# The 128-row expert pass with the weights stationary: gate and up leave with the inner units on the partitions

## The chip, the core and the metric

The kernel runs on one core of a Trainium2 chip. The metric is the device time of one execution, in microseconds (us), as the median of several runs. Beside the timed runs there is one profiled execution; all rows below are from it.

## The reference, cut to what matters

The kernel computes one inference step of a decoder layer (attention, a gated delta rule, a mixer) for 1024 prompt rows and 8 sample rows. The change touches only the last large part, a mixture of 32 experts. Each row goes to two experts, and each expert is a gated network with 512 inner units:

```python
def block_ffn(args):
    xblk, e = args
    return (jax.nn.silu(xblk @ w_gate[e]) * (xblk @ w_up[e])) @ w_down[e]
```

Here `xblk` has rows of 1024 channels, `w_gate` and `w_up` are 1024 x 512 and `w_down` is 512 x 1024, all in float32.

## The kernel before

The stages run one after the other: norm, attention, decode attention, delta rule, its decode, mixer, routing, experts, combination. Between them all engines meet. Routing sorts the rows by expert into blocks. `stage_experts` then runs a loop over pairs of blocks; here the loop runs 16 times. Each turn of the loop, called a pass below, has a heavy block of 128 rows (`p` = 0) and a light one of 64 rows (`p` = 1). Each has its own three weight slots in SBUF (`wg`, `wu`, `wd`, views of `m.ring`, 2048 KB each).

TensorE computes out = stationary.T @ moving: the second argument of `nc.tensor.matmul` is loaded into the array (LDWEIGHTS, shown as PEld), the third streams through it (MATMUL, shown as PE). A float32 product is two such pairs of instructions; a transpose is one pair. In names of the profile, `out<-moving,stationary`, so `ex_ps_g<-ring,ex_xT` is the gate product with the rows `xT` stationary and the weights in the ring moving.

For the heavy block the order on TensorE is written out by hand: gate (line 2519), up (2523), turning of the first half of the next light block's rows (`turn_x(1, 0)`, line 2501), turning of the hidden rows (`turn_hid`, 2506), turning of the second half, and the down product (2535). The gate and the up product each have the rows in the array and move 512 columns of weights for each of the 8 channel groups. Their results have the rows on the partitions. ScalarE makes silu of the gate (2607), VectorE multiplies it with up into `hid` (2588), TensorE turns `hid` in four transposes into `h_ps`, VectorE copies that into `hidT` (2591), and only then can the down product start, which wants the inner units on the partitions. VectorE also moves the turned rows out of PSUM, in `copy_x` (2575).

The light block follows with the same steps; its gate and up product share the array, each with 64 columns of it. SyncE issues the weight loads of the next pass (2172): each waits until TensorE has finished with the slot. GpSimd gathers the rows (2473), ScalarE stores the results (2617).

Inner unit n of the expert is held as n = 4q + c: `hid[:, k::4]` takes every fourth column, and the rows of `w_down` lie on the partitions in the same order.

Two other places of the kernel load the array from strided data and are used below. In attention the tokens of head group 0 are contiguous, those of group 1 are taken at every fourth column of `hT`:

```python
def perm_tokens(hT, g, t, k):

    if g == 0:
        return hT[:, k, t * P:(t + 1) * P]
    if g == 1:
        s = 512 * (t % 2) + t // 2
        return hT[:, k, s:s + 4 * (P - 1) + 1:4]
    return hT[:, k, t:t + 8 * (P - 1) + 1:8]
```

They are the stationary operand of line 437, `nc.tensor.matmul(bank, perm_tokens(m.hT, g, t, k), weights[:, k, :], ...)`. Group 0 is worked on until about 291 us of the span, group 1 from there to about 539 us. And line 317 turns normalised rows with `hs[0:n, t % 2, k::KD]`, every eighth column, in the array.

Of the kernel before, what the change touches and what calls it, by code (L numbers as in the profile page):

```python
# [22 lines left out]
ALU = mybir.AluOpType  # L23
# [3 lines left out]
P = 128  # L27
D = 1024
KD = D // P
# [43 lines left out]
def bcast(ap, shape):  # L73
    return ap.to_broadcast(shape)
# [109 lines left out]
def semaphores(nc, m, stage, names):  # L184

    return {x: semaphore(nc, m, f"{stage}_{x}") for x in names.split()}
# [2221 lines left out]
def stage_experts(nc, m):  # L2408
# [3 lines left out]
    with ExitStack() as ctx:  # L2412
        def sb(name, shape, dt=F32):
            return ctx.enter_context(nc.sbuf_tensor("ex_" + name, shape, dt))[:]

        wg, wu = ([m.ring[:, 3 * p + i, :].rearrange("p (k n) -> p k n", k=KD) for p in range(2)] for i in range(2))
        wd = [m.ring[:, 3 * p + 2, :].rearrange("p (k n) -> p k n", k=4) for p in range(2)]
        x = sb("x", [P, 2, D])
        xT = sb("xT", [P, 2, KD, P])
        gated = sb("gated", [P, 512])  # L2420
        hid = sb("hid", [P, 512])
        hidT = sb("hidT", [P, 2, 4, P])
# [3 lines left out]
        g_ps, u_ps = (ctx.enter_context(nc.psum_tensor("ex_ps_" + n, [P, 512], F32))[:] for n in "gu")  # L2426
        h_ps = ctx.enter_context(nc.psum_tensor("ex_h_turned", [P, 4, P], F32))[:]
        y_ps = ctx.enter_context(nc.psum_tensor("ex_y_ps", [P, 2, 512], F32))[:]
        S = semaphores(nc, m, "ex", "gate_done up_done down_done x_turned xT_ready silu_done hid_ready hid_turned "
                       "hidT_ready y_copied column_ready fetch_next all_stored x_padded")  # L2430
# [5 lines left out]
        def pairs(kind):  # L2436
            return nc.values_load(m.n_pairs[0:1, 0:1], engines=(kind,), min_val=1, max_val=MAXH)
# [5 lines left out]
        with nc.Block() as block:  # L2443
# [50 lines left out]
            @block.tensor  # L2494
            def _(pe):
                n = pairs(CE.PE)

                def turn_x(p, half):
                    for c in range(4):
                        k = 4 * half + c  # L2500
                        mm = nc.tensor.transpose(x_ps[:, k, :], x[:, p, k::KD], m.ident)
                    mm.then_inc(S["x_turned"], 1)

                def turn_hid():
                    for k in range(4):
                        mm = nc.tensor.transpose(h_ps[:, k, :], hid[:, k::4], m.ident)
                    mm.then_inc(S["hid_turned"], 1)

                pe.wait_ge(S["x_padded"], 1)
                pe.wait_ge(x_landed[0], 16)  # L2510
                turn_x(0, 0)
                turn_x(0, 1)
                with pe.Fori(0, n) as i:
                    b = i * 2
                    pe.wait_ge(g_landed[0], i * 16 + 16)
                    pe.wait_ge(S["xT_ready"], b * 2 + 2)
                    pe.wait_ge(S["silu_done"], b + 1)
                    for k in range(KD):
                        mm = nc.tensor.matmul(g_ps, xT[:, 0, k, :], wg[0][:, k, :], start=(k == 0), stop=(k == KD - 1))  # L2519
                    mm.then_inc(S["gate_done"], 1)  # L2520
                    pe.wait_ge(u_landed[0], i * 16 + 16)
                    for k in range(KD):
                        mm = nc.tensor.matmul(u_ps, xT[:, 0, k, :], wu[0][:, k, :], start=(k == 0), stop=(k == KD - 1))  # L2523
                    mm.then_inc(S["up_done"], 1)
                    pe.wait_ge(x_landed[1], i * 16 + 16)
                    turn_x(1, 0)
                    pe.wait_ge(S["hid_ready"], b + 1)
                    turn_hid()
                    turn_x(1, 1)
                    pe.wait_ge(S["hidT_ready"], b + 1)  # L2530
                    pe.wait_ge(d_landed[0], i * 16 + 16)
                    pe.wait_ge(S["y_copied"], b * 2 + 1)
                    for half in range(2):
                        for k in range(4):
                            mm = nc.tensor.matmul(y_ps[:, half, :], hidT[:, 0, k, :],  # L2535
                                                  wd[0][:, k, 512 * half:512 * (half + 1)],
                                                  start=(k == 0), stop=(k == 3))
                        mm.then_inc(S["down_done"], 1)

                    b = i * 2 + 1  # L2540
                    pe.wait_ge(g_landed[1], i * 16 + 16)
                    pe.wait_ge(u_landed[1], i * 16 + 16)
                    pe.wait_ge(S["xT_ready"], b * 2 + 2)
                    pe.wait_ge(S["silu_done"], b + 1)
                    for k in range(KD):
                        for side, bank, w, sem in ((low, g_ps, wg[1], "gate_done"), (high, u_ps, wu[1], "up_done")):
                            mm = nc.tensor.matmul(bank[side, :], xT[:, 1, k, 0:LIGHT], w[:, k, :],  # L2547
                                                  start=(k == 0), stop=(k == KD - 1))
                            if k == KD - 1:
                                mm.then_inc(S[sem], 1)  # L2550
                    pe.wait_ge(x_landed[0], i * 16 + 32)
                    turn_x(0, 0)
                    pe.wait_ge(S["hid_ready"], b + 1)
                    turn_hid()
                    turn_x(0, 1)
                    pe.wait_ge(S["hidT_ready"], b + 1)
                    pe.wait_ge(d_landed[1], i * 16 + 16)
                    pe.wait_ge(S["y_copied"], b * 2 + 1)
                    for k in range(4):
                        for half, side in enumerate((low, high)):  # L2560
                            mm = nc.tensor.matmul(y_ps[side, half, :], hidT[:, 1, k, 0:LIGHT],
                                                  wd[1][:, k, 512 * half:512 * (half + 1)],
                                                  start=(k == 0), stop=(k == 3))
                            if k == 3:
                                mm.then_inc(S["down_done"], 1)

            @block.vector
            def _(dve):
                nc.vector.memset(x[high, 1, :], 0.0).then_inc(S["x_padded"], 1)
                n = pairs(CE.DVE)  # L2570

                def copy_x(p, half, turned):
                    k, r = slice(4 * half, 4 * half + 4), rows_of[p]
                    dve.wait_ge(S["x_turned"], turned)
                    nc.vector.tensor_tensor(xT[:, p, k, 0:r], x_ps[:, k, 0:r],  # L2575
                                            bcast(m.ln2[:, k].unsqueeze(2), [P, 4, r]), ALU.mult
                                            ).then_inc(S["xT_ready"], 1)

                copy_x(0, 0, 1)
                copy_x(0, 1, 2)  # L2580
                with dve.Fori(0, n) as i:
                    for p in range(2):
                        b = i * 2 + p
                        r = rows_of[p]
                        side = slice(0, P) if p == 0 else high
                        dve.wait_ge(S["up_done"], b + 3)
                        dve.wait_ge(S["silu_done"], b + 2)
                        nc.vector.tensor_tensor(hid[0:r], u_ps[side], gated[side], ALU.mult).then_inc(S["hid_ready"], 1)  # L2588
                        copy_x(1 - p, 0, b * 2 + 3)
                        dve.wait_ge(S["hid_turned"], b + 1)  # L2590
                        nc.vector.tensor_copy(hidT[:, p, :, 0:r], h_ps[:, :, 0:r]).then_inc(S["hidT_ready"], 1)  # L2591
                        copy_x(1 - p, 1, b * 2 + 4)

            @block.scalar
# [223 lines left out]
```

## Time and profile before

| | us |
|---|---|
| median of 3 runs | 3146.37 |
| lowest, highest | 3143.31, 3148.72 |
| profiled execution, its own time | 3138.79 |
| its span, first to last instruction | 3137.1 |

The profiled execution is 7.6 us under the median. Its span is 1.7 us less than its own time. "Busy" of an engine is time in which it shows an instruction; TensorE's clock is given as the share of full speed that was granted, 1.00 being 2.4 GHz and 0.50 being 1.2 GHz. Instructions of one line that follow each other are merged in a timeline: the row then has the start of the first, the time to the end of the last, and a count.

### The profile page before, as it was taken

The numbers are of one execution on the slowest core, as the hardware profiler recorded it, in microseconds if no ns is written. First come the engines' busy times: TensorE is split into PE (matmuls) and PEld (weight loads), VectorE is DVE, ScalarE is ACT, GpSimd is POOL, SyncE is SP. The second block draws the span as 40 slices with busy tenths as digits, with TensorE's granted clock in tenths as the row PEclk, the third lists the DMA queues.
The fourth block names the chain that finished last, engine by engine and source line by source line (L and its number), as shares of the span: only waits on it lengthen the run. The fifth ranks groups of instructions, "written<-read, shape, count | busy, mean of one in ns | idle before, by whom it ended". The sixth has DMA issues, their size and how long they took to land. (4 is left out here: it accounts for less than half of the span.)

```text
span 3137.1 us, 33349 instructions
## 1 busy us (share of the span) xinstructions
PE 2847.1 (91%) x12984; PEld 1945.4 (62%) x12984; DVE 897.9 (29%) x1773; ACT 627.4 (20%) x1392; POOL 500.3 (16%) x519
## 2 busy tenths in 40 slices
PE   7999999998389999999999888999999499999993
PEld 4555776775167777777777776888855244444441
DVE  3332222222713333433433432212111411111113
ACT  2221212121013332323323332112000011111110
POOL 2112112112222222322312210000000000000002
PEclk9999999999679999999999969999999699999997
DMA  6002002100601101101100135662031399999995
GB/s 221 11 8 98 14 24 62 37 31 32 241 1 28 28 1 29 28 1 29 29 4 25 29 137 166 215 209 89 21 111 55 124 414 405 374 380 380 382 383 219
DMA packets 162033, 397.80 MB, mean 127 GB/s; under 512 B 11131, under 2 KB 102523, under 8 KB 149567
## 3 DMA queue, kind: packets, MB, share of 16 engines
q1 hardware_dynamic: 151662, 361.58, 31.5%
q0 software_dynamic: 6176, 21.83, 1.9%
q10 hardware_dynamic: 4064, 12.59, 1.0%
q8 instruction: 90, 1.47, 0.2%
q14 instruction: 41, 0.34, 0.0%
HBM read 323.02 MB, written 73.14 MB: 126 GB/s over the span
## 5 line engine op out<-in xcount | busy, mean ns | idle before, releaser
L437 PE MATMUL at_p<-ring,hT 128*128 128x512 f32 x1152 | 535.1, 612 | 5.2 <-DMA ring<-in_w_in 5.2
L1000 PE MATMUL dn_p<-hT,ring 128*128 128x344 f32 x1536 | 483.6, 460 | 14.5 <-DVE dn_nq L1395 12.0
L437 PEld LDWEIGHTS at_p<-ring,hT 128*128 128x128 f32 x1152 | 303.9, 273 | 164.2 <-issue 80.0
L1000 PEld LDWEIGHTS dn_p<-hT,ring 128*128 128x128 f32 x1536 | 282.1, 193 | 137.3 <-DVE dn_nq L1395 13.5
L1876 PE MATMUL mx_prod<-hT,ring 128*128 128x256 f32 (+1 forms) x1024 | 233.2, 381 | 2.9 <-PEq L2676 2.9
L1876 PEld LDWEIGHTS mx_prod<-hT,ring 128*128 128x128 f32 x1024 | 194.4, 190 | 31.1 <-issue 3.1
L2588 DVE TENSOR_TENSOR ex_hid<-ex_ps_u,ex_gated 128x512 f32<-128x512 f32 (+1 forms) x32 | 22.2, 692 | 507.6 <-PE ex_ps_u L2523 272.9
L1570 POOL TENSOR_TENSOR ring<-ring,dn_level 128x512 f32<-128x512 f32 x96 | 127.2, 1342 | 148.3 <-DVE ring L1414 80.3
L574 DVE COPY oBT<-at_p 128x256 f32<-128x256 f32 (+1 forms) x96 | 52.4, 546 | 285.0 <-PE at_p L487 284.7
L1552 POOL TENSOR_SCALAR ring<-ring,conv_w 128x1024 f32<-128x1024 f32 x24 | 71.9, 2998 | 363.0 <-ACT ring L1219 363.0
L1876 PE MATMUL mx_prod<-oBT,ring 128*128 128x256 f32 (+1 forms) x512 | 118.2, 384 | 12.2 <-DMA ring<-in_w_out_b 12.2
L2535 PE MATMUL ex_y_ps<-ring,ex_hidT 128*128 128x512 f32 x256 | 114.1, 598 | 6.6 <-DVE ex_hidT L2591 6.6
L1374 DVE SCALAR_TENSOR_TENSOR ring<-ring,conv_w 128x1024 f32<-128x1024 f32 x72 | 98.5, 1369 | 65.0 <-POOL ring L1552 64.5
L2519 PE MATMUL ex_ps_g<-ring,ex_xT 128*128 128x512 f32 x256 | 115.8, 606 | 0.9 <-DVE ex_xT L2575 0.9
L1876 PEld LDWEIGHTS mx_prod<-oBT,ring 128*128 128x128 f32 x512 | 98.3, 192 | 27.1 <-DMA ring<-in_w_out_b 12.6
L2547 PE MATMUL ex_ps_u<-ring,ex_xT 128*64 128x512 f32 x256 | 113.3, 595 | 0.0
L2547 PE MATMUL ex_ps_g<-ring,ex_xT 128*64 128x512 f32 x256 | 113.3, 595 | 0.0
L2523 PE MATMUL ex_ps_u<-ring,ex_xT 128*128 128x512 f32 x256 | 112.5, 592 | 0.0
L503 PEld LDWEIGHTS at_p<-at_kv,oBT 128*128 128x128 f32 x560 | 79.1, 197 | 47.2 <-issue 27.0
L2614 ACT ACTIVATE ex_y<-ex_y_ps 128x512 f32<-128x512 f32 (+1 forms) x64 | 38.1, 595 | 338.8 <-PE ex_y_ps L2535 244.5
L1484 DVE TENSOR_TENSOR dn_Tt<-dn_Tt,dn_x 128x512 f32<-128x512 f32 x96 | 66.0, 688 | 125.9 <-PE dn_x L1125 125.9
L1117 PE MATMUL dn_x<-ring 128*128 128x128 f32 x768 | 96.1, 277 | 5.0 <-issue 4.2
(427 smaller groups left out, 3860.6 us busy)
## 6 DMA issues: line engine op xcount, KB each, us to landing
ring<-in_w_e_gate SPq DMA_DIRECT2D x32, 2048.0 KB, 12.0
ring<-in_w_e_up SPq DMA_DIRECT2D x32, 2048.0 KB, 15.6
ring<-in_w_e_down SPq DMA_DIRECT2D x32, 2048.0 KB, 14.3
y_scratch<-tails SPq DMA_DIRECT2D x16, 2048.0 KB, 8.2
ring<-in_w_in SPq DMA_DIRECT2D x13, 2048.0 KB, 14.1
ring<-in_w_in SPq DMA_DIRECT2D x32, 512.0 KB, 6.7
ring<-in_cache_swa_kv SPq DMA_DIRECT2D x6, 2048.0 KB, 13.5
mx_w_a<-in_w_out_a SPq DMA_DIRECT2D x32, 256.0 KB, 2.8
```

What stands on the lines that cost most here:

```text
L437: mm = nc.tensor.matmul(bank, perm_tokens(m.hT, g, t, k), weights[:, k, :], start=(k == 0), stop=(k == KD - 1))
L503: mm = nc.tensor.matmul(po[:, c:c + E], pT[:, hp % 2, h, blk * P:(blk + 1) * P], kv[:, (n - 1 + blk) % 3, 1, c:c + E], start=(blk == blks[ ...
L1000: mm = nc.tensor.matmul(bankp[j][:, 0:C3], weights[:, k, WPOS[part], :], m.hT[:, k, j * C3:(j + 1) * C3], start=(k == 0), stop=(k == KD - 1))
L1117: mm = nc.tensor.matmul(x[u][:, c, :], Us[:, 4 * u + c, :], T[:, 4 * u + c, :], start=True, stop=True)
L1374: ins = nc.vector.scalar_tensor_tensor(out=conv[:, 0:SEQ], in0=raw[:, tap:tap + SEQ], scalar=m.conv_w[:, cw, tap:tap + 1], in1=conv[:, 0:SEQ],
L1552: nc.gpsimd.tensor_scalar(conv[:, 0:SEQ], raw[:, 0:SEQ], m.conv_w[:, cw, 0:1], None, ALU.mult).then_inc(S["tap0"], 1)
L1570: nc.gpsimd.tensor_tensor(half(Us, u), half(U_, u), bcast(level[:, 1 + lev, :].unsqueeze(1), [P, 4, P]), ALU.mult).then_inc(S["Us_ready"], 1)
L1876: mm = nc.tensor.matmul(prod[:, 3 * (n % 2) + i, 0:width], w[:, k, cols], src[:, k, start:start + width], start=(k == 0), stop=(k == KD - 1))
L2519: mm = nc.tensor.matmul(g_ps, xT[:, 0, k, :], wg[0][:, k, :], start=(k == 0), stop=(k == KD - 1))
L2523: mm = nc.tensor.matmul(u_ps, xT[:, 0, k, :], wu[0][:, k, :], start=(k == 0), stop=(k == KD - 1))
L2535: mm = nc.tensor.matmul(y_ps[:, half, :], hidT[:, 0, k, :], wd[0][:, k, 512 * half:512 * (half + 1)], start=(k == 0), stop=(k == 3))
L2547: mm = nc.tensor.matmul(bank[side, :], xT[:, 1, k, 0:LIGHT], w[:, k, :], start=(k == 0), stop=(k == KD - 1))
```

## The change

Gate and up of the heavy block swap their operands. A slice of 128 weight columns, every fourth one from c on, is loaded into the array, and the 128 rows move through it. Each product is now 4 slices by 8 channel groups of 128 x 128 x 128 where it was 8 of 128 x 128 x 512. The results have the inner units on the partitions, four groups of 128 rows beside each other in the same PSUM bank. VectorE's product of up and silu is written straight into `hidT[:, 0]`, so the four transposes of `hid` and the copy out of `h_ps` are left out for this block, and TensorE waits once in place of twice. The light block is as before; the semaphores `hid_ready` and `hid_turned` now count it alone.

```diff
-                    for k in range(KD):
-                        mm = nc.tensor.matmul(g_ps, xT[:, 0, k, :], wg[0][:, k, :], start=(k == 0), stop=(k == KD - 1))
+                    for c in range(4):
+                        for k in range(KD):
+                            mm = nc.tensor.matmul(g_ps[:, c * P:(c + 1) * P], wg[0][:, k, c::4], xT[:, 0, k, :],
+                                                  start=(k == 0), stop=(k == KD - 1))
                     mm.then_inc(S["gate_done"], 1)
                     pe.wait_ge(u_landed[0], i * 16 + 16)
-                    for k in range(KD):
-                        mm = nc.tensor.matmul(u_ps, xT[:, 0, k, :], wu[0][:, k, :], start=(k == 0), stop=(k == KD - 1))
+                    for c in range(4):
+                        for k in range(KD):
+                            mm = nc.tensor.matmul(u_ps[:, c * P:(c + 1) * P], wu[0][:, k, c::4], xT[:, 0, k, :],
+                                                  start=(k == 0), stop=(k == KD - 1))
                     mm.then_inc(S["up_done"], 1)
                     pe.wait_ge(x_landed[1], i * 16 + 16)
                     turn_x(1, 0)
-                    pe.wait_ge(S["hid_ready"], b + 1)
-                    turn_hid()
                     turn_x(1, 1)
...
-                    pe.wait_ge(S["hid_ready"], b + 1)
+                    pe.wait_ge(S["hid_ready"], i + 1)
                     turn_hid()
...
-                        nc.vector.tensor_tensor(hid[0:r], u_ps[side], gated[side], ALU.mult).then_inc(S["hid_ready"], 1)
-                        copy_x(1 - p, 0, b * 2 + 3)
-                        dve.wait_ge(S["hid_turned"], b + 1)
-                        nc.vector.tensor_copy(hidT[:, p, :, 0:r], h_ps[:, :, 0:r]).then_inc(S["hidT_ready"], 1)
+                        if p == 0:
+                            nc.vector.tensor_tensor(hidT[:, 0].rearrange("p c r -> p (c r)"), u_ps, gated, ALU.mult
+                                                    ).then_inc(S["hidT_ready"], 1)
+                            copy_x(1, 0, b * 2 + 3)
+                        else:
+                            nc.vector.tensor_tensor(hid[0:r], u_ps[side], gated[side], ALU.mult
+                                                    ).then_inc(S["hid_ready"], 1)
+                            copy_x(0, 0, b * 2 + 3)
+                            dve.wait_ge(S["hid_turned"], i + 1)
+                            nc.vector.tensor_copy(hidT[:, 1, :, 0:r], h_ps[:, :, 0:r]).then_inc(S["hidT_ready"], 1)
                         copy_x(1 - p, 1, b * 2 + 4)
```

## Rows read from the trace of the kernel before

**Rows 1.** Windows: stretch, busy us per engine, granted clock, DMA share, GB/s.
```profile
2493.78:3096.00 602.22, 566.86 (x1928) 248.35 (x1928) 74.09 (x130) 76.31 (x111) 36.18 (x64) 0.99 0.93 369
...
2699.88:2736.91 37.03, 35.20 (x121) 15.39 (x121) 4.55 (x9) 4.85 (x7) 2.26 (x4) 1.00 0.98 388
```
**Rows 2.** Waits in the experts' stage: total us, times, longest us.
```profile
PE ex_h_turned L2506 <- DVE ex_hid L2588: 20.2, 32, 0.8
...
PE ex_x_turned L2501 <- DMA ex_x<-h_scratch,ex_column: 7.5, 1, 7.5
PE ex_y_ps L2535 <- DVE ex_hidT L2591: 6.6, 16, 0.4
```
**Rows 3.** Waits of SyncE's queue in that stage: total us, times, longest us.
```profile
SPq L2172 <- PE ex_ps_u L2523: 94.4, 15, 6.3
...
SPq L2172 <- PE ex_ps_g L2519: 84.5, 15, 5.7
```
**Rows 4.** Timeline of one heavy block: start us, us, engine, line, operation.
```profile
2720.42 7.13 PE L2519 MATMUL ex_ps_g<-ring,ex_xT 128*128 128x512 f32 x16
...
2727.39 7.03 PE L2523 MATMUL ex_ps_u<-ring,ex_xT 128*128 128x512 f32 x16
...
2734.26 0.60 PE L2501 MATMUL ex_x_turned<-ident,ex_x 128*128 128x128 f32 x4
...
2734.55 0.69 DVE L2588 TENSOR_TENSOR ex_hid<-ex_ps_u,ex_gated 128x512 f32<-128x512 f32 x1 [17.13 <-PE ex_ps_u L2523]
...
2735.30 0.75 PE L2506 MATMUL ex_h_turned<-ident,ex_hid 128*128 128x128 f32 x4 [0.44 <-DVE ex_hid L2588]
...
2736.08 0.69 DVE L2591 COPY ex_hidT<-ex_h_turned 128x512 f32<-128x512 f32 x1 [0.51 <-PE ex_h_turned L2506]
...
2736.91 7.13 PE L2535 MATMUL ex_y_ps<-ring,ex_hidT 128*128 128x512 f32 x16 [0.41 <-DVE ex_hidT L2591]
```
**Rows 5.** Timeline, gate of the first pass and of the second.
```profile
2496.63 3.62 PE L2519 MATMUL ex_ps_g<-ring,ex_xT 128*128 128x512 f32 x4 [0.87 <-DVE ex_xT L2575]
...
2535.32 1.13 PE L2519 MATMUL ex_ps_g<-ring,ex_xT 128*128 128x512 f32 x2
```
**Rows 6.** Line 1117, 128x128 float32 products, contiguous: timeline of loads, durations ns (min/median/max).
```profile
1106.14 1.87 PEld L1117 LDWEIGHTS dn_x<-ring 128*128 128x128 f32 x16
...
L1117 PE MATMUL dn_x<-ring x16: 275/275/275, 1106.3 to 1107.9; 128*128 128x128 f32 x16
```
**Rows 7.** Loads of line 437, contiguous, then every fourth column: durations ns (min/median/max).
```profile
L437 PEld LDWEIGHTS at_p<-ring,hT x12: 186/190/190, 101.6 to 106.0; 128*128 128x128 f32 x12
...
L437 PEld LDWEIGHTS at_p<-ring,hT x12: 307/308/330, 402.8 to 407.3; 128*128 128x128 f32 x12
```
**Rows 8.** Timeline, first two loads of such a group, contiguous, then every fourth column.
```profile
101.58 0.30 PEld L437 LDWEIGHTS at_p<-ring,hT 128*128 128x128 f32 x2
...
402.76 0.54 PEld L437 LDWEIGHTS at_p<-ring,hT 128*128 128x128 f32 x2
```
**Rows 9.** Windows over loads at every fourth column while DMA is busy, at both clocks.
```profile
290.90:294.40 3.50, 3.50 (x6) 1.59 (x6) 0.00 (x0) 0.60 (x1) 0.00 (x0) 0.50 1.05 394
295.20:298.00 2.80, 2.80 (x8) 2.08 (x7) 0.00 (x0) 0.00 (x0) 0.00 (x0) 1.00 1.05 386
```
**Rows 10.** Timeline, single loads at half clock: every fourth column, then contiguous.
```profile
291.98 0.34 PEld L437 LDWEIGHTS at_p<-ring,hT 128*128 128x128 f32 x1 [0.50 <-issue]
...
2497.64 0.34 PEld L2519 LDWEIGHTS ex_ps_g<-ring,ex_xT 128*128 128x128 f32 x1 [0.52 <-issue]
```
**Rows 11.** Timeline, eight loads at every eighth column for transposes.
```profile
14.07 0.97 PEld L317 LDWEIGHTS n_hps<-ident,n_h 128*128 128x128 f32 x8 [1.15 <-DVE n_h L301]
```
**Rows 12.** Windows over the end of the delta rule: busy, granted clock.
```profile
1790.00:1800.00 10.00, 6.72 (x36) 4.62 (x35) 3.05 (x10) 2.84 (x8) 0.00 (x0) 1.00 0.00 1
1800.00:1810.00 10.00, 8.85 (x28) 6.53 (x28) 2.97 (x9) 1.57 (x5) 0.00 (x0) 0.51 0.00 0
```

## The prediction, made blind

> **What bounds the kernel now.** I read the windows first. In a pass of the experts' loop TensorE is busy for 35.2 of 37.03 us at full clock, while VectorE and ScalarE are under 5 us; DMA is nearly full too, 0.98 [rows 1]. Two things near their limit ask which one waits for the other. The waits answer it: on TensorE's side the only wait on a transfer is 7.5 us, once, for the first rows; no weight is waited for [rows 2]. On SyncE's side each weight load waits for a product that must free the slot, 15 times each [rows 3]. So TensorE's order sets the pace, and DMA fills what it is given. What TensorE does not fill is the two handovers to VectorE at the hidden rows, 20.2 us over 32 blocks and 6.6 us over 16 [rows 2].
>
> The timeline of one heavy block gives the place of the change [rows 4]. Gate starts at 2720.42, down at 2736.91: 16.49 us. Gate and up fill 13.84 of it, to the turning at 2734.26; each has 16 passes of the array at 0.43 us (7.03 us, less the tail of the last). The remaining 2.65 us are the first turning, the wait for the hidden rows, their turning, the second turning and the wait for the copy.
>
> **What the change removes.** The hidden rows' turning, the copy behind it and one handover. Now VectorE starts 0.13 us after the last up product ends (2734.55 against 2727.39 + 7.03 = 2734.42), takes 0.69 us, and TensorE starts down about 0.14 us after VectorE's last write (2736.77 to 2736.91) [rows 4]. Afterwards the last up product moves 128 columns and lasts 0.275 us [rows 6]. From its start to the start of down: 0.275 + 0.13 + 0.69 + 0.14 = 1.24 us. The eight turnings of the next rows run in that time: four took 0.60 us [rows 4], so eight are done in about 1.1 us. They cost nothing while VectorE's product covers them; uncovered they would add at most 0.2 us. VectorE's copies of turned rows come after its product and have the 7 us of the down product as cover, and silu of the gate is covered by the whole up product. SyncE's loads for the next pass are issued later in this pass, but no weight was waited for before, and a longer pass gives them more time.
>
> **What it adds.** Gate and up had 2 x 8 x 2 = 32 array loads per pass of the loop; they will have 2 x 4 x 8 x 2 = 128, each with 128 moving columns. The moved columns in total are the same, 128 x 128 against 32 x 512. So the question is what a load costs when only 128 columns hide it. The dense row for this is the delta rule's 128 x 128 product: 16 loads in 1.87 us, the last 0.19 of it its own, so 1.68 / 15 = 0.112 us per pass, with loads under the products [rows 6]. Were that all, gate and up would take 14.3 us, nearly as now.
>
> But those loads are contiguous, and the new slices take every fourth weight column, `wg[0][:, k, c::4]`. Line 437 has the same kind of load both ways: 190 ns contiguous, 308 ns at every fourth column [rows 7]. Durations contain a latency that overlaps, so I use starts. The first two loads of a group run without a product to wait for. Contiguous, the pair ends 0.30 us after its start, and less the second's 0.19 the step is 0.11 us, which is also the dense pace of rows 6. At every fourth column it ends after 0.54 us, and less the second's 0.33 the step is 0.21 us [rows 7, 8]. The step doubles, and hidden under 512 moving columns it never showed. DMA traffic does not change it much: at 386 GB/s seven such loads were busy 2.08 us, about 0.30 each [rows 9].
>
> The Trainium skill says in Advanced Engine Details and Errata, section SBUF Cachelines, that successive accesses must hit the same 16-byte line for full performance, and pay a penalty when each goes to another one; a step of four float32 is just such a line each time. It gives no size for the penalty; the direction agrees with rows 7 and 8.
>
> **The sum.** I take 0.213 us per pass, between 0.21 of the pair and twice the dense step's load. Lower bound 0.112 (the stride costs nothing), upper bound 0.213 + 0.107 = 0.32, if a slow load and a product could not overlap (0.107 is a quarter of the 0.43 us in which 512 columns move). The value between is the one row with the same operation and the same stride. From the first gate product to the last up product: 127 x 0.213 = 27.05 us. To down: 1.24. Together 28.29 in place of 16.49, so +11.80 us per pass. Fifteen passes give +177.0.
>
> The first pass is apart. It took 2535.32 - 2496.63 = 38.69 us, 1.66 more than the 37.03 of the others [rows 1, 5]: its first four products took 3.62 us where two of the second pass took 1.13, the clock being at half. At half clock a load at every fourth column takes 0.34 us, the same as a contiguous one [rows 9, 10], so the slow clock adds nothing to a gate that is bound by strided loads: this pass gets 11.80 - 1.66 = +10.14. In all +187 us: 3138.8 + 187 = 3326 for an execution like the profiled one, and, as the median lies 7.6 above it, **3334 us** (+6.0%).
>
> **Rivals.** *The stride costs nothing in a dense stream; faster.* The transposes of line 317 load every eighth column, and eight of them took 0.97 us, at most 0.12 each [rows 11]. If float32 products did as these do, a pass goes 127 x 0.112 + 1.24 = 15.46 us in place of 16.49, -1.03, and sixteen give -16: about 3130. Against it is that rows 7 and 8 are of the product itself, with the same step of four. It decides if the dense step stays under 0.120 us, where 127 steps and 1.24 us make the 16.49 of now. In the Trainium skill, TensorE: Matmul & The Clock Gate, section LDWEIGHTS (loading the stationary operand), a load's time goes by its number of columns alone, 107 ns at 128; by that rule this rival would hold, and the pairs of rows 8 disagree with it. Chance 0.05.
>
> *The clock falls in gate and up; slower still.* Now they stream columns without a gap; then products of 0.107 us come every 0.213. At the end of the delta rule products with gaps kept 2.4 GHz for ten us from 1790 on, and then the granted clock went to 1.2 [rows 12]. Here the products are spaced more evenly and a dense down product follows each time. If it falls, the loads keep their step [rows 9, 10], and the price lies in the turnings and in down: four of down's steps slowed as the first gate's four, which cost 1.66, 16 x 1.7 = +27, about 3361; were all of each down product slow, 16 x 7 = +112, about 3446. Chance 0.08, mostly for the smaller.
>
> *Slow loads wait longer.* If the dense step were the whole excess of rows 7 above the dense one, 0.112 + 0.118 = 0.230, the loss grows by 127 x 0.017 x 16 = 35 us, to 3368. If load and product do not overlap, 127 x 0.107 x 16 = 217 more, 3551. Against both: the dense contiguous row shows load and product overlapping fully. The former is inside the range, the latter has 0.04.
>
> *DMA becomes the bound.* It was at 0.98 with passes of 37 us; at 49 us it has a quarter more time for the same bytes. No time from this. That the change does not do its work is excluded by the operands in the diff: the same products, summed in the same groups.
>
> **From cases to numbers.** The forecast with its bounds 0.21 to 0.23 has 0.82; faster 0.05; clock 0.08; no overlap 0.04; nothing in balance 0.01. The forecast case alone spans 3320 to 3370, from the two steps and some 8 us for the spread between runs. The range is widened to 3315 to 3385 for the small clock case; about 0.87 lies in it. By 0.2%, about what a measurement of this kernel can tell from no change: faster 0.05, same 0.02, slower 0.93.
>
> **What the changed profile would show.** Loads of gate and up at about 0.31 us each with steps of 0.21, products of 0.27 us every 0.21, gate and up 27 us together, down starting 1.2 us after the last up product's start, passes of 49 us, DMA share near 0.75, no wait on weights. Steps of 0.11 there would prove the first rival, a granted clock under 1.00 inside the loop the second, steps of 0.32 the third. The prediction is wrong if the two-load pair does not stand for a long stream.

## The result, and the profile after

| | median us | lowest, highest | runs |
|---|---|---|---|
| before | 3147.55 | 3143.31, 3148.85 | 4 |
| changed | 3374.59 | 3372.25, 3376.15 | 4 |

The changed kernel is slower: ratio 1.0723, 95% interval 1.0705 to 1.0742, or +227 us. The forecast was 3334 with a range of 3315 to 3385. The direction, the place and the mechanism were as forecast; the size was 41 us short, and nearly all of that lies in one term.

The windows of the changed kernel show a whole pass of the loop, its gate, its up, and a stretch of the very first gate (columns as in [rows 1]).
```profile
2759.34:2810.96 51.62, 50.58 (x214) 38.61 (x212) 3.86 (x7) 4.85 (x7) 2.26 (x4) 1.00 0.73 278
...
2759.34:2774.38 15.04, 15.04 (x66) 15.04 (x65) 0.00 (x0) 2.47 (x3) 0.00 (x0) 1.00 0.88 360
2774.38:2789.31 14.93, 14.93 (x65) 14.93 (x65) 0.00 (x0) 0.60 (x1) 0.00 (x0) 1.00 0.38 140
...
2501.20:2507.00 5.80, 5.78 (x25) 5.79 (x25) 0.00 (x0) 0.00 (x0) 0.98 (x1) 0.50 0.97 350
```
A pass takes 51.62 us where it took 37.03 [rows 1], and DMA has gone from 0.98 to 0.73. In gate and up the loads (second engine column) are now busy all the time; over the whole pass before it was 15.4 of 37 us [rows 1]. Up has 64 loads in 14.93 us: a step of 0.2333 us. The clock is at 1.00 in both.

The timeline of the same heavy block, beside [rows 4]:
```profile
2759.34 15.20 PE L2520 MATMUL ex_ps_g<-ex_xT,ring 128*128 128x128 f32 x64
2774.38 15.10 PE L2526 MATMUL ex_ps_u<-ex_xT,ring 128*128 128x128 f32 x64
...
2788.61 0.86 PE L2526 MATMUL ex_ps_u<-ex_xT,ring 128*128 128x128 f32 x3
...
2789.31 1.04 PE L2501 MATMUL ex_x_turned<-ident,ex_x 128*128 128x128 f32 x8
...
2789.60 0.69 DVE L2591 TENSOR_TENSOR ex_hidT<-ex_ps_u,ex_gated 128x512 f32<-128x512 f32 x1 [33.26 <-PE ex_ps_u L2526]
...
2790.43 7.13 PE L2537 MATMUL ex_y_ps<-ring,ex_hidT 128*128 128x512 f32 x16
```
Gate to down is 31.09 us (16.49 before). From the start of the turning to down it is 1.12 us (2789.31 to 2790.43), where 2.65 stood. So the handover was shortened, and gate and up grew from 13.84 to 29.97 us.

The durations of up's loads and products (ns, min/median/max):
```profile
L2526 PEld LDWEIGHTS ex_ps_u<-ex_xT,ring x1024: 329/330/330, 2516.1 to 3305.2; 128*128 128x128 f32 x171
L2526 PE MATMUL ex_ps_u<-ex_xT,ring x1024: 397/397/397, 2516.2 to 3305.3; 128*128 128x128 f32 x171
```
Every load lasts 330 ns. In [rows 7] 308 was the median at every fourth column and 330 the maximum. TensorE's only wait on a transfer is still that for the first rows. SyncE's waits are still for TensorE, and longer than in [rows 3]:
```profile
PE ex_x_turned L2501 <- DMA ex_x<-h_scratch,ex_column: 8.2, 1, 8.2
...
SPq L2172 <- PE ex_ps_u L2526: 215.4, 15, 14.4
SPq L2172 <- PE ex_ps_g L2520: 204.8, 15, 13.7
```

### The profile page after: what moved, and what is told of

Same layout as the page of the kernel before. It is cut to its first block and busy times, and to the rows that moved or that the text cites. A ratio compares the mean times of both kernels' runs of the same rounds, so it can differ in the third digit from the quotient of the medians.

```text
span 3374.3 us, 36293 instructions
## 1 busy us (share of the span) xinstructions
PE 3096.1 (92%) x14456; PEld 2319.5 (69%) x14456; DVE 887.2 (26%) x1757; ACT 627.4 (19%) x1392; POOL 499.4 (15%) x519
## 5 line engine op out<-in xcount | busy, mean ns | idle before, releaser
L2520 PEld LDWEIGHTS ex_ps_g<-ex_xT,ring 128*128 128x128 f32 x1024 | 240.1, 329 | 13.4 <-issue 13.4
L2520 PE MATMUL ex_ps_g<-ex_xT,ring 128*128 128x128 f32 x1024 | 243.2, 400 | 0.9 <-DVE ex_xT L2577 0.9
L2526 PE MATMUL ex_ps_u<-ex_xT,ring 128*128 128x128 f32 x1024 | 241.6, 397 | 0.0
L2526 PEld LDWEIGHTS ex_ps_u<-ex_xT,ring 128*128 128x128 f32 x1024 | 240.5, 330 | 0.0
L2591 DVE TENSOR_TENSOR ex_hidT<-ex_ps_u,ex_gated 128x512 f32<-128x512 f32 x16 | 11.1, 691 | 529.3 <-PE ex_ps_u L2526 529.3
```

Of the source, the lines that this page charges most:

```text
L2520: mm = nc.tensor.matmul(g_ps[:, c * P:(c + 1) * P], wg[0][:, k, c::4], xT[:, 0, k, :], start=(k == 0), stop=(k == KD - 1))
L2526: mm = nc.tensor.matmul(u_ps[:, c * P:(c + 1) * P], wu[0][:, k, c::4], xT[:, 0, k, :], start=(k == 0), stop=(k == KD - 1))
```

## The experiments

All start from the changed kernel. "Step" is the time from one load or product to the next, taken in up: its start to the start of the turning behind it, divided by 64.

**Contiguous slices (e1).** The theory is that the loss comes from the step of four columns; the main rival is that it comes from many loads with few moving columns.

```diff
-    nc.tensor.matmul(g_ps[:, c * P:(c + 1) * P], wg[0][:, k, c::4], xT[:, 0, k, :],
+    nc.tensor.matmul(g_ps[:, c * P:(c + 1) * P], wg[0][:, k, c * P:(c + 1) * P], xT[:, 0, k, :],
...
-    src = (m.w_e_gate, m.w_e_up, m.w_e_down)[w][bass.ds(e, 1)].rearrange("a (p k) n -> (a p) (k n)", p=P)
-    sp.dma_start(m.ring[:, 3 * p + w, :], src).then_inc(m.expert_landed[w][p], 16)
+    w_e = (m.w_e_gate, m.w_e_up, m.w_e_down)[w][bass.ds(e, 1)]
+    dst = m.ring[:, 3 * p + w, :]
+    if w == 2 and p == 0:
+        src = w_e.rearrange("a (k p) n -> p (a k) n", p=P)
+        dst = dst.rearrange("p (k n) -> p k n", k=4)
+    else:
+        src = w_e.rearrange("a (p k) n -> (a p) (k n)", p=P)
+    sp.dma_start(dst, src).then_inc(m.expert_landed[w][p], 16)
```
(and `wu` like `wg`)

> The changed kernel with contiguous slices: the array is loaded with weight columns c*128 to c*128+127 in place of every fourth from c on, and the heavy block's down weights land in the matching order (rows c*128+q in place of 4q+c), in pieces of 4 KB in place of 16 KB. Same number of loads and products. Theory 1, the step of four columns makes the load slow: steps fall from 0.233 to 0.112 us, first gate product to down takes 127 x 0.112 + 1.34 = 15.6 us in place of 31.1 (16.48 before the change), so 16 x 0.9 = 15 us under the kernel before: about 3133. Rival, the loss lies in the many loads with only 128 moving columns each, whatever their layout: steps stay near 0.233, about 3375. Second rival: DMA, at 0.98 with passes of 37 us, becomes the bound with smaller pieces: steps of 0.112, but waits on weights, 3147 or more.

Measured: 3127.89 us, beside 3144.24 for the kernel before on the same chip; ratio 0.9943, 95% interval 0.993 to 0.9957. Its timeline:
```profile
2718.25 7.41 PE L2526 MATMUL ex_ps_g<-ex_xT,ring 128*128 128x128 f32 x64
2725.50 7.31 PE L2532 MATMUL ex_ps_u<-ex_xT,ring 128*128 128x128 f32 x64
2732.65 1.04 PE L2507 MATMUL ex_x_turned<-ident,ex_x 128*128 128x128 f32 x8
2733.76 7.13 PE L2543 MATMUL ex_y_ps<-ring,ex_hidT 128*128 128x512 f32 x16
```
The same 64 loads take 7.15 us, a step of 0.1117, and gate to down is 15.51 us. The number of loads and the 128 moving columns are those of the changed kernel, so neither is the loss: the layout of what is loaded is. This version is also faster than both kernels, than the one before by 0.6%. Its passes put DMA close to its limit, and no wait on weights followed; TensorE's only wait on a transfer is that for the first rows:
```profile
2718.25:2754.30 36.05, 35.01 (x215) 23.04 (x213) 3.85 (x7) 4.85 (x7) 2.27 (x4) 1.00 0.99 395
...
PE ex_x_turned L2507 <- DMA ex_x<-h_scratch,ex_column: 8.3, 1, 8.3
```

**The down weights as they were (e2).** Only the first part of e1's diff, that of the products.

> As the kernel with contiguous slices, but the down weights land as before, in pieces of 16 KB. It pairs inner units with other rows of the down weights than the reference does; work and traffic are the same. If the smaller pieces cost nothing, its time is that of the other within 3 us (about 3133); if DMA suffers from them, this one is faster by what they cost.

Measured: 3124.44 us, ratio 0.9932 (0.992 to 0.9944), 3.5 us under e1. The intervals overlap, and a pass takes what it takes in e1:
```profile
2715.99:2752.04 36.05, 35.01 (x215) 23.04 (x213) 3.85 (x7) 4.85 (x7) 2.26 (x4) 1.00 1.00 395
```
So the 4 KB pieces cost nothing in a pass. What differs between the two profiled executions lies in the first pass and ahead of it.

**Every second column (e3).** Slices `256 * (c // 2) + c % 2`, step 2, with the down weights to match.

```diff
-    wg[0][:, k, c::4]
+    wg[0][:, k, 256 * (c // 2) + c % 2:256 * (c // 2) + c % 2 + 255:2]
...
+    w_e = (m.w_e_gate, m.w_e_up, m.w_e_down)[w][bass.ds(e, 1)]
+    dst = m.ring[:, 3 * p + w, :]
+    if w == 2 and p == 0:
+        src = w_e.rearrange("a (h p j) n -> p (a h) (j n)", p=P, j=2)
+        dst = dst.rearrange("p (h n) -> p h n", h=2)
...
```
(and `wu` like `wg`)

> The changed kernel with slices of every second column (down weights in the matching order, pieces of 8 KB). A step of two float32 leaves two reads in each 16 bytes. Theory a, two reads in a line are enough for full speed: steps of 0.112 us, as contiguous, about 3133. Theory b, the cost goes with the step in proportion (one line per 4, per 2, per 1 reads): about 0.16 us, 127 x 0.05 x 16 = 100 us above that, about 3230. Theory c, any step over one column reads at the slow rate: 0.233 us, about 3375.

Measured: 3138.25 us, ratio 0.9979 (0.9968 to 0.999).
```profile
2728.54 7.70 PE L2532 MATMUL ex_ps_u<-ex_xT,ring 128*128 128x128 f32 x64
2736.08 1.05 PE L2507 MATMUL ex_x_turned<-ident,ex_x 128*128 128x128 f32 x8
```
7.54 us for 64 loads, a step of 0.118. Two reads in each 16 bytes come within 6% of the contiguous loads; theory a is nearest.

**Every third column (e7).** `wg[0][:, k, c:c + 382:3]`, and the same for `wu`.

> The changed kernel with slices of every third column (c, c+3, ... for 128 of them; they overlap, and the inner units are not those of the reference; work and number of loads are the same). 128 reads at step 1, 2, 3, 4 touch 32, 64, 96, 128 pieces of 16 bytes. Theory, the time goes by pieces once it exceeds the 0.107 us of the columns: at step 4 the pieces take 0.213, so at step 3 0.160 plus up to 0.020, a step of 0.16 to 0.18 us, 127 x 0.06 x 16 = 120 us over the contiguous kernel, 3230 to 3270. Rival, two reads per piece at full speed and all below at the slow one: 0.233 us, about 3375.

Measured: 3257.69 us, ratio 1.0373 (1.0341 to 1.0406).
```profile
2732.04 11.36 PE L2526 MATMUL ex_ps_u<-ex_xT,ring 128*128 128x128 f32 x64
2743.24 1.04 PE L2501 MATMUL ex_x_turned<-ident,ex_x 128*128 128x128 f32 x8
```
11.20 us, a step of 0.175, within the 0.16 to 0.18 of the theory; the rival's 0.233 is out. The time goes by the pieces of 16 bytes that a load touches: 0.2333 us for 128 (1.82 ns each), 0.175 for 96 (1.82) and 0.118 for 64 (1.84); for 32 it is 0.112, so there something else sets the pace.

Up to a step of four the pieces grow as the step does, so a time that goes by the step itself would fit these runs as well. The kernel before parts the two: head group 2 of line 437 takes every eighth column, which is twice the step and the same 128 pieces.
```profile
L437 PEld LDWEIGHTS at_p<-ring,hT x342: 312/313/338, 559.9 to 754.0; 128*128 128x128 f32 x171
```
Its loads last 313 ns where those at every fourth column lasted 308 [rows 7]. These are durations under 512 moving columns and not steps, but a load of twice the time would show in them.

**64 moving rows (e5).** The open question of this and the next two: the two first loads of a group were 0.213 us apart, the stream has 0.233.

```diff
-    nc.tensor.matmul(g_ps[:, c * P:(c + 1) * P], wg[0][:, k, c::4], xT[:, 0, k, :],
+    nc.tensor.matmul(g_ps[:, c * P:c * P + 64], wg[0][:, k, c::4], xT[:, 0, k, 0:64],
...
+    nc.vector.memset(g_ps, 0.0)
+    nc.vector.memset(u_ps, 0.0)
```
(and `u_ps` with `wu` alike; VectorE clears both banks once, ahead of the loop)

> The changed kernel, every fourth column loaded, but only rows 0 to 63 of the heavy block move through gate and up (the other 64 rows are left out there). Open is why the steps are 0.233 us where the two first loads of a group are 0.213 apart. Theory a, the product's reads of its rows collide with the load's: half the rows, half the excess, 0.223, so 127 x 0.010 x 16 = 20 us less, about 3354. Theory b, the excess belongs to each load: steps stay 0.233, about 3375.

Measured: 3394.42 us, ratio 1.0809 (1.0777 to 1.084), longer than either theory said. The timeline, and the windows of gate, up, and what follows:
```profile
2729.06 15.14 PE L2526 MATMUL ex_ps_u<-ex_xT,ring 128*128 128x64 f32 x64
2743.99 1.91 PE L2501 MATMUL ex_x_turned<-ident,ex_x 128*128 128x128 f32 x8
2745.70 8.41 PE L2537 MATMUL ex_y_ps<-ring,ex_hidT 128*128 128x512 f32 x16
```
```profile
2714.07:2729.06 14.99, 14.99 (x67) 14.99 (x65) 0.00 (x0) 2.47 (x3) 0.00 (x0) 0.62 0.83 348
2729.06:2743.99 14.93, 14.93 (x65) 14.93 (x66) 0.00 (x0) 0.60 (x1) 0.00 (x0) 0.50 0.38 140
2743.99:2754.11 10.12, 10.12 (x27) 5.16 (x29) 1.54 (x3) 0.60 (x1) 1.10 (x2) 0.78 0.67 233
2754.11:2767.52 13.41, 12.44 (x61) 4.76 (x61) 2.50 (x4) 1.19 (x2) 1.16 (x2) 1.00 0.90 325
```
The step is 0.2333 still, so the moving rows' reads have no part in it (theory b). The extra time goes with the clock: it falls to 1.2 GHz within gate, stays there through up, and comes back in down. The loads do not notice. What pays is what follows: the turning starts 1.71 us before down where it was 1.12, and down's row is 8.41 us long where it was 7.13. That is (1.71 - 1.12) + (8.41 - 7.13) = 1.87 us in this pass. Passes of two kinds alternate; the one before this has a shorter down:
```profile
2693.39 7.26 PE L2537 MATMUL ex_y_ps<-ring,ex_hidT 128*128 128x512 f32 x16
...
2661.73:2714.07 52.34, 51.37 (x215) 39.47 (x213) 4.04 (x7) 4.84 (x7) 2.27 (x4) 0.74 0.71 272
2714.07:2767.52 53.45, 52.48 (x215) 39.84 (x213) 4.04 (x7) 4.84 (x7) 2.26 (x4) 0.71 0.69 262
```
Against 51.62 us of the changed kernel the two kinds are 0.72 and 1.83 us longer, 1.28 on average over the loop, and 16 x 1.28 = 20 us. The ratio is 0.0086 over that of the changed kernel, some 27 us, from two runs and so with some 10 us of doubt either way. This is the second rival of the prediction, in a kernel that is not the one predicted.

**64 moving rows and 64 loaded columns (e6).**

```diff
-    nc.tensor.matmul(g_ps[:, c * P:(c + 1) * P], wg[0][:, k, c::4], xT[:, 0, k, :],
+    nc.tensor.matmul(g_ps[0:64, c * P:c * P + 64], wg[0][:, k, c:256:4], xT[:, 0, k, 0:64],
...
```
(`u_ps` with `wu` and the clearing as in e5)

> As the one with 64 moving rows, and each load takes 64 columns in place of 128 (every fourth; half of each slice's inner units is left out, too). Theory b1, the excess is a fixed 0.020 us per load: 0.107 + 0.020 = 0.127 us. Theory b2, it goes with the columns: 0.117 us. By 127 steps the pass falls from 31.1 to 17.5 or 16.2 us from gate to down; 3158 or 3137.

Measured: 3136.06 us, ratio 0.9988 (0.9975 to 1.0).
```profile
2726.38 7.84 PE L2526 MATMUL ex_ps_u<-ex_xT,ring 128*64 128x64 f32 x64
2734.15 1.16 PE L2501 MATMUL ex_x_turned<-ident,ex_x 128*128 128x128 f32 x8
...
2718.77:2734.15 15.38, 15.38 (x131) 15.31 (x128) 0.00 (x0) 3.07 (x4) 0.00 (x0) 1.00 0.99 412
```
7.77 us, a step of 0.121: between the two theories, nearer to the one in proportion, and 1.90 ns for each of 64 pieces. The window over gate and up shows the clock at 1.00: 64 rows move per load as in e5, but they come every 0.121 us, and the clock did not fall.

**Slow and fast loads in turn (e8).**

```diff
-    wg[0][:, k, c::4]
+    wg[0][:, k, c::4] if k % 2 == 0 else wg[0][:, k, c * P:(c + 1) * P]
```
(and `wu` like `wg`)

> The changed kernel with every fourth column loaded for even channel groups and 128 contiguous columns for odd ones (inner units mixed, so not the reference's result; the number of loads and products is the same). A float32 product loads twice, so two slow loads are followed by two fast ones. Open is where the 0.020 us lie by which the steps of 0.233 exceed the 0.213 between the two first loads of a group. Theory a, they belong to every slow load (in proportion to its pieces of 16 bytes): two steps of 0.233, two of 0.112, gate 64 x 0.1725 = 11.0 us. Theory b, only a slow load that follows a slow one pays them: steps of 0.213, 0.233, 0.112, 0.112, gate 64 x 0.1675 = 10.7 us. The whole: 3374.6 less 127 x 0.061 x 16 = 124 us or 134 us, 3250 or 3240; the steps decide, not the time.

Measured: 3245.02 us, ratio 1.0322 (1.0277 to 1.0368). Timeline of up, then durations of four loads of a gate, two strided and the two contiguous ones behind them (ns, min/median/max), then the starts of these four and of the strided one that follows:
```profile
2726.00 11.15 PE L2526 MATMUL ex_ps_u<-ex_xT,ring 128*128 128x128 f32 x64
2736.98 1.04 PE L2501 MATMUL ex_x_turned<-ident,ex_x 128*128 128x128 f32 x8
```
```profile
L2520 PEld LDWEIGHTS ex_ps_g<-ex_xT,ring x2: 310/320/331, 2714.9 to 2715.1; 128*128 128x128 f32 x2
...
L2520 PEld LDWEIGHTS ex_ps_g<-ex_xT,ring x2: 190/199/208, 2715.3 to 2715.5; 128*128 128x128 f32 x2
```
```profile
2714.90 0.31 PEld L2520 LDWEIGHTS ex_ps_g<-ex_xT,ring 128*128 128x128 f32 x1 [0.81 <-issue]
...
2715.11 0.44 PEld L2520 LDWEIGHTS ex_ps_g<-ex_xT,ring 128*128 128x128 f32 x2
...
2715.35 0.32 PEld L2520 LDWEIGHTS ex_ps_g<-ex_xT,ring 128*128 128x128 f32 x2
...
2715.48 0.19 PEld L2520 LDWEIGHTS ex_ps_g<-ex_xT,ring 128*128 128x128 f32 x1
...
2715.59 0.31 PEld L2520 LDWEIGHTS ex_ps_g<-ex_xT,ring 128*128 128x128 f32 x1
```
10.98 us for 64 loads, 0.1716 each: theory a would give 11.04, theory b 10.72. So every slow load brings its excess with it, not only one behind another. The single steps are those of neither theory: 0.21, 0.24, 0.13 and 0.11 us by these starts. The sum is theory a's, but the excess falls one load later. The durations show the same: the slow load behind a contiguous one lasts 310 ns, the slow load behind a slow one 331, the contiguous load behind a slow one 208, and the one behind that 190. A load behind a slow one is some 20 ns longer, whichever kind it is.

**The handover put back (e4).** `turn_hid()` with its wait returns between the two turnings, and VectorE writes `hid` and copies `h_ps` as before.

```diff
                     turn_x(1, 0)
+                    pe.wait_ge(S["hid_ready"], b + 1)
+                    turn_hid()
                     turn_x(1, 1)
...
-                        if p == 0:
-                            nc.vector.tensor_tensor(hidT[:, 0].rearrange("p c r -> p (c r)"), u_ps, gated, ALU.mult
-                                                    ).then_inc(S["hidT_ready"], 1)
...
+                        nc.vector.tensor_tensor(hid[0:r], u_ps[side], gated[side], ALU.mult).then_inc(S["hid_ready"], 1)
+                        copy_x(1 - p, 0, b * 2 + 3)
+                        dve.wait_ge(S["hid_turned"], b + 1)
+                        nc.vector.tensor_copy(hidT[:, p, :, 0:r], h_ps[:, :, 0:r]).then_inc(S["hidT_ready"], 1)
```

> The changed gate and up products, but the handover of before is put back: VectorE writes hid, TensorE turns it, VectorE copies it. The result is not the reference's, since hid is turned once too often; only the time is meant. Theory: the last up product to down took 3.07 us before and 1.34 after the change, so this costs 16 x 1.73 = 28 us more than the changed kernel: about 3402. Rival, the slow loads hid that gain: no difference, about 3375.

Measured: 3397.12 us, ratio 1.0802 (1.0783 to 1.082), where the changed kernel has 1.0723: 0.0079 of 3145, or 25 us.
```profile
2740.90 0.60 PE L2501 MATMUL ex_x_turned<-ident,ex_x 128*128 128x128 f32 x4
2741.93 0.75 PE L2506 MATMUL ex_h_turned<-ident,ex_hid 128*128 128x128 f32 x4 [0.43 <-DVE ex_hid L2592]
...
2743.53 7.13 PE L2539 MATMUL ex_y_ps<-ring,ex_hidT 128*128 128x512 f32 x16 [0.42 <-DVE ex_hidT L2595]
```
From the turning to down it is 2.63 us again, in place of 1.12: 1.51 us a pass, 16 x 1.51 = 24 us. The gain of the handover is real and the slow loads do not hide it. The 28 expected counted from the last up product's start, and so took part of the longer old product for a part of the gain.

## Why the prediction was right in kind and short in size

*What bounds the kernel.* Held. TensorE still sets the pace, no weight is waited for, and DMA at 0.73 was not the bound, as forecast with 0.75.

*What the change removes.* Held to about 0.1 us: last up product to down is 2788.61 + 2 x 0.233 = 2789.08 to 2790.43, 1.35 us for a forecast of 1.24. The difference is the last product, which lasts 0.397 us behind a slow load and not the 0.275 of the contiguous row. VectorE's start 0.13 after it and TensorE's start 0.14 after VectorE came out as taken from before. The eight turnings were covered.

*What it adds.* The mechanism held, and e1 shows it: the layout alone turns +227 us into -16. The term "127 x 0.213 = 27.05 us" was mis-sized: the step measured 0.2333, so the term is 29.63, and 127 x 0.0203 x 16 = 41 us is what the forecast lacked. The prediction's step was the start of the first load of a pair to the start of the second. e8 shows that a slow load's excess falls on the load behind it, so the pair's first step could not contain it. The rows had a hint: in [rows 7] the longest load, 330 ns, was 22 over the median, and it was the second of the pair. The bound of 0.230, from the durations, was nearer the truth than the value taken. So the prediction's own sign of being wrong came, as far as the size goes: the pair did not stand for a long stream.

That the time still fell into the range was in part luck. The forecast case alone ended at 3370, under the 3374.59 measured; the range reached it by what was added for a fall of the clock, and the clock did not fall.

*The first pass.* Held: at half clock the 25 loads that the window touches fill its 5.80 us, about 0.232 each, the step of full clock. From its first gate product to that of the second pass it is 51.64 us, as in the other passes, where it was 38.69 before: it lost 1.66 us less than the others, as forecast.

*Rivals.* "The stride costs nothing" is out (0.2333 against the 0.120 at which it would have decided). The Trainium skill's rule for it, in TensorE: Matmul & The Clock Gate, section LDWEIGHTS (loading the stationary operand), is that a load goes by its number of columns, which makes an estimate of 107 ns for 128. It fits the contiguous loads (0.1117 us in e1) and not those at every fourth column. "The clock falls" did not come about in the changed kernel (1.00 in gate and up) but did with 64 moving rows, at 1.28 us a pass on average for the 1.7 that was worked out. "No overlap" is out, since the step would have been 0.32 and halving the rows in e5 would have shortened it. The rule of the Trainium skill that spoke against the change, in Advanced Engine Details and Errata, section SBUF Cachelines, wants at least two hits in a line of 16 bytes and gives no size. For the loads of these products e3 and e7 give it: two hits in a line are nearly free (0.118 against 0.112), fewer cost 1.82 ns for each line. The transposes do not follow that rule, neither those of line 317 [rows 11] nor the turning behind up in the changed kernel: both load every eighth column, one float32 per line, and eight of the turnings take 1.04 us, 0.13 each.

What stays open is what the excess of 0.020 us per slow load is made of. It is not the moving rows (e5), not DMA (gate at 0.88 and up at 0.38 have the same step), and it goes roughly with the pieces (e3, e6, e7). Open is also why the loads of the transposes escape the cost.

## What to carry to other kernels

In this kernel, swapping stationary and moving operands to save a transpose was worth it only where the new stationary slices were contiguous (0.6%) or left two float32 in each 16 bytes (0.2%). Here the permutation could be put into the layout of the next weight matrix, by the transfer that loads it anyway. When a slow load hides under many moving columns, its duration in the trace is a price that a change to fewer moving columns will call in. And to price a stream, take a stream: the first step of a burst may leave its cost to the next.

## What the runs showed of the hardware that was not expected

- In a float32 product a load of 128 columns, one per 16 bytes, has a step of 0.2333 us at 2.4 GHz (up of the changed kernel) and at 1.2 GHz (up of e5), so it gains nothing from the faster clock; contiguous loads have 0.112 at 2.4 GHz. A transpose's load at every eighth column shows no such cost.
- With a load every 0.2333 us, the clock fell in gate and up when 64 rows moved per load (e5) and stayed at 2.4 GHz when 128 did, with the loads busy all the time in both. With a load every 0.121 us it stayed at 2.4 GHz with 64 rows, too (e6).
- With the loads unchanged, moving 64 rows in place of 128 made the kernel slower (ratio to the kernel before 1.0809 against 1.0723, each beside its own runs of it), through the clock of what comes after.
